# Depthwise convolution of a streaming encoder: elementwise accumulates replaced by column-tiled matmuls

### Which function is being tuned?

```
def conformer_conv(a, g, hist, conv_w, conv_b, ln_g, ln_b):
    u = a * jax.nn.sigmoid(g)
    ext = jnp.concatenate([hist, u], axis=1)          # 30 rows of history in front
    y = lax.conv_general_dilated(ext, conv_w[:, None, :], window_strides=(1,),
        padding='VALID', feature_group_count=C_CONV) + conv_b     # width 31, depthwise
    y = jax.nn.silu(layer_norm(y, ln_g, ln_b))
    return y, ext[:, ext.shape[1] - 30:]
```

### Which lines change?

The conv moves to TensorE. Each 128-channel tile is taken as four groups of 32 channels. SP copies `ext` by 32 DMAs per layer into two buffers `rep`, so that for each group the 128 partitions hold the same 32 channels four times, shifted by 0, 1, 2 and 3 columns. A stationary of 128 x 32 holds four taps of these channels on four diagonals; eight of them, at column offsets 0, 4, ... 28, cover 32 taps (the last is zero). So a tile is 8 x 4 matmuls of 318 columns in float32 (not the split format), the four groups writing rows 0, 32, 64 and 96 of one bank. GpSimd makes the stationaries `wconv` from the taps and an identity (four instructions of 1024 columns per layer). ScalarE copies the result from the bank, adds the bias and drops the 30 columns between the groups (`save_conv`); the LayerNorm then works on 288 columns instead of 318, its mean and variance one turn earlier. The accumulates, products and sums go. The conv weights are brought in the new order by eight DMAs into a cleared buffer, and 32 transposes. Some buffers move to make room.

```
             # SP
+            def replicate(b):
+                for j in range(4):
+                    for g in range(4):
+                        sp.dma_start(rep[b][QUAD * j:QUAD * (j + 1), g, :, :],
+                                     ext[QUAD * g:QUAD * (g + 1), 2 * b:2 * b + 2, j:j + SPAN]).then_inc(rep_in[b], 16)
...
                         for q in range(2):
                             load(q, u + 4 * i + 2 * q - 2, strip_view("w_out", m, 0, D, (2 * i + q) * STRIP))
+                        if i == 0:
+                            sp.wait_ge(u_ready, m + 1)
+                            sp.wait_ge(st_ready, m + 1)
+                            replicate(0)
+                            replicate(1)
...
             # ScalarE
+                def save_conv(ct):
+                    act.wait_ge(conv_done, 4 * m + ct + 1)
+                    for src, dst, n in ((0, 0, SEQ), (SAMPLE_AT, SEQ, DEC)):
+                        last = act.activation(y[:, ct * T + dst:ct * T + dst + n], bank(1 + 2 * (ct % 2), lo=src, n=n),
+                                              ACT.Identity, bias=par[:, cvec(0, m, ct):cvec(0, m, ct) + 1])
+                    last.then_inc(yc_saved, 1)
...
                     save_pT(n)
-                    products(7 + PROD_ITEM * n, 7 + PROD_ITEM * (n + 1))
+                    if n < CT:
+                        save_conv(n)
                     if n >= 1:
                         save_att(n - 1)
-                    if n == 7:
+                    if n == 6:
...
             # VectorE
-                conv(0, CONV_FIRST)
                 ropes(m, 5, [proj[:, (Q + k) * T:(Q + k + 1) * T] for k in range(4)], (4, 5, 6, 7))
-                conv(CONV_FIRST, CONV_EARLY)
                 ropes(m, 9, [proj[:, (K + k) * T:(K + k + 1) * T] for k in range(4)], (4, 5, 6, 7))
...
-                conv(CONV_EARLY, CONV_LATE)
                 softmax_max(0)
                 for n in range(10):
                     if n < 9:
                         softmax_max(n + 1)
                     softmax_norm(n)
-                    if n <= 6:
-                        conv(CONV_LATE + n * CONV_ITEM, CONV_LATE + (n + 1) * CONV_ITEM if n < 6 else len(DVE_STEPS))
                     if n == 6:
-                        dve.wait_ge(conv_ready, (m + 1) * len(DVE_STEPS))
-                        dve.wait_ge(pconv_ready, (m + 1) * POOL_SUMS)
-                        dve.tensor_tensor(yc[:, 2, :], yc[:, 2, :], yc2[:], ALU.add).then_inc(yc_ready, 1)
-                    if n == 7:
                         dve.wait_ge(mu_done, m + 1)
...
             # GpSimd
+            pool.memset(trow[:], 0.0).then_inc(trow_zero, 1)
+            pool.wait_ge(trow_zero, 1)
+            for l in range(DEPTH):
+                for j in range(4):
+                    n = len(range(j, TAPS, 4))
+                    pool.dma_start(trow[0:n, l, :, j, :],
+                                   ins["conv_w"][l, j:TAPS:4, :].rearrange("k (g c) -> k g c", c=QUAD)).then_inc(taps_in, 16)
...
+            def conv_weights(m, ct):
+                if 4 * m + ct >= 2:
+                    pool.wait_ge(conv_done, 4 * m + ct - 1)
+                n = (m * CT + ct) * 4 * TQ
+                eye = stack[:].rearrange("p (o c) -> p o c", o=1).to_broadcast([P, 4 * TQ, QUAD])
+                tap = tap4[:, n:n + 4 * TQ].rearrange("p (n o) -> p n o", o=1).to_broadcast([P, 4 * TQ, QUAD])
+                pool.tensor_tensor(wconv[:, ct % 2, :, :], eye, tap, ALU.mult).then_inc(wconv_ready, 1)
...
             # TensorE
+                def conv(ct):
+                    pe.wait_ge(rep_in[ct // 2], 256 * (m + 1))
+                    pe.wait_ge(wconv_ready, 4 * m + ct + 1)
+                    if ct < 2:
+                        pe.wait_ge(max_ready, 10 * m + ct + 1)
+                    else:
+                        pe.wait_ge(yc_saved, 4 * m + ct - 1)
+                    for q in range(TQ):
+                        for g in range(4):
+                            last = pe.matmul(bank(1 + 2 * (ct % 2), slice(QUAD * g, QUAD * (g + 1)), n=CO),
+                                             wconv[:, ct % 2, g * TQ + q, :],
+                                             rep[ct // 2][:, g, ct % 2, 4 * q:4 * q + CO], start=(q == 0), stop=(q == TQ - 1))
+                    last.then_inc(conv_done, 1)
...
                 logits(1)
+                conv(0)
                 for n in range(10):
                     turn(n)
                     if n < 8:
                         logits(n + 2)
+                    if n < 3:
+                        conv(n + 1)
                     if n >= 1:
                         values(n - 1)
-                    if n == 6:
+                    if n == 5:
                         conv_mean()
-                    if n == 8:
+                    if n == 7:
                         conv_var()
```

More of the change, by code:

```diff
@@ L56 @@
 U_LAYER = 2 * (U_UP + U_DOWN) + U_IN + U_OUT
[L57 to L66, removed]
+QUAD = P // 4
+TQ = (TAPS + 3) // 4
+GROUPS = CC // QUAD
+SPAN = CO + 4 * (TQ - 1)
 SPAN0 = (0, P, T - P)
@@ L140, in build @@
         par = sb("par", [P, 120])
-        taps = sb("taps", [P, DEPTH * CT * TAPS])
-        ext = sb("ext", [P, CT, EXT])
+        tap4 = sb("tap4", [P, DEPTH * GROUPS * TQ])
+        ext = sb("ext", [P, CT, EXT + 1])
         kiT = sb("kiT", [P, T])
@@ L537, in mixer @@
                 act.activation(proj[:, G * T:Q * T], proj[:, G * T:Q * T], ACT.Sigmoid).then_inc(sig_ready, 1)
[L539 to L556, removed]
+                def save_conv(ct):
[4 more added lines that the diff above has]
+                    last.then_inc(yc_saved, 1)
                 in_step(4, False)
-                products(0, 4)
                 in_step(5, False)
@@ L601, in save_att @@
                         act.activation(hh[:, 4 + hp, :], y[:, (4 + hp) * T:(5 + hp) * T], ACT.Copy).then_inc(hh_ready, 1)
-                products(4, 7)
                 softmax_exp(0)
@@ L680, in _ @@
             act.wait_ge(taps_T, 1)
-            act.activation(taps[:], bank(1, n=DEPTH * CT * TAPS), ACT.Copy).then_inc(par_ready, 1)
+            act.activation(tap4[:], bank(1, n=DEPTH * GROUPS * TQ), ACT.Copy).then_inc(par_ready, 1)
             for l in range(DEPTH):
@@ L1026, in _ @@
             dve.memset(epsc[:, 1:2], 4.0 * EPS)
+            dve.memset(ext[:, :, EXT:EXT + 1], 0.0)
             dve.memset(ext[:, :, 0:HIST], 0.0).then_inc(ms_ready, 1)
@@ L1089, in _ @@
                     step(u + 4, i)
[L1091 to L1097 removed]
+                conv_weights(m, 2)
+                conv_weights(m, 3)
                 step(u + U_IN + 4, 0)
@@ L1335, in mixer @@
                     last.then_inc(vrow_T, 1)
+                def conv(ct):
[11 more added lines that the diff above has]
+                    last.then_inc(conv_done, 1)
                 def conv_mean():
-                    pe.wait_ge(yc_ready, m + 1)
+                    pe.wait_ge(yc_saved, 4 * m + 4)
                     for ct in range(CT):
-                        last = pe.matmul(bank(1, n=CO), ones[:], yc[:, ct, :], start=(ct == 0), stop=(ct == CT - 1))
+                        last = pe.matmul(bank(1), ones[:], y[:, ct * T:(ct + 1) * T], start=(ct == 0), stop=(ct == CT - 1))
                     last.then_inc(mu_done, 1)
@@ L1345, in conv_var @@
                         pe.wait_ge(csq_ready, 4 * m + ct + 1)
-                        pe.matmul(bank(3, n=CO), ones[:], y[:, (ct % 2) * CO:(ct % 2 + 1) * CO], start=(ct == 0),
+                        pe.matmul(bank(3), ones[:], sq[:, ct % 2, :], start=(ct == 0),
                                   stop=(ct == CT - 1)).then_inc(csq_used, 1)
@@ L1477, in _ @@
             pe.transpose(bank(6, n=120), prow[:], ident[0:120, 0:120]).then_inc(par_T, 1)
-            pe.wait_ge(taps_in, 16)
+            pe.wait_ge(taps_in, 16 * 4 * DEPTH)
             pe.wait_ge(x_ready, 6)
-            for j in range(DEPTH * CT):
-                last = pe.transpose(bank(1, lo=TAPS * j, n=TAPS), trow[:, j * P:(j + 1) * P], ident[0:TAPS, 0:TAPS])
+            for n in range(DEPTH * GROUPS):
+                last = pe.transpose(bank(1, lo=TQ * n, n=TQ),
+                                    trow[:, n // GROUPS, n % GROUPS].rearrange("k j c -> k (j c)"), ident[0:TQ, 0:TQ])
             last.then_inc(taps_T, 1)
```

86 lines of the change are left out of this document (35 added, 51 removed).

### Where does the old version spend its time?

How to read it: one execution, slowest core, us unless ns; L and a number is a source line. 1 busy time by engine, 2 the same in 40 slices (tenths; PEclk the granted TensorE clock), 3 DMA queues, 4 the chain that set the end, 5 groups by cost and what they waited for, 6 DMA issues and landing times.

```text
span 1389.6 us, 24055 instructions
## 1 busy us (share of the span) xinstructions
PE 1266.4 (91%) x9033; PEld 1202.5 (87%) x9033; DVE 936.1 (67%) x1555; ACT 655.4 (47%) x1100; POOL 290.0 (21%) x214
## 2 busy tenths in 40 slices
PE   5999999999367899999989999999966689999998
PEld 4999999889255899999989999987964479999998
DVE  3766644779996676664476665466999957766543
ACT  3544444444365654444455444454335475544432
POOL 3000000546461610000020000035564425000000
PEclk9999999999757999999999999999985599999998
DMA  5454555523200435454535455553340023545451
GB/s 173 141 184 159 164 173 164 161 92 125 87 0 1 161 122 181 151 165 156 165 119 184 154 171 164 164 190 122 106 138 1 0 70 123 173 160 180 144 167 58
DMA packets 179540, 184.63 MB, mean 133 GB/s; under 512 B 6627, under 2 KB 174827, under 8 KB 179470
## 3 DMA queue, kind: packets, MB, share of 16 engines
q1 hardware_dynamic: 178030, 181.93, 40.6%
q0 software_dynamic: 1056, 1.62, 0.5%
q10 hardware_dynamic: 384, 0.13, 0.0%
HBM read 179.73 MB, written 3.93 MB: 132 GB/s over the span
## 4 chain that ended last, share of the span: by engine, by line
PE 68%; DVE 25%; ACT 3%; issue 3%; DMA 0%; DVEq 0%; SPq 0%; ACTq 0%
PE ps L1110 21%; PE ps L1112 20%; PE ps L1111 20%; DVE yc L950 6%; DVE score L866 2%; DVE acc L736 2%; DVE m L864 2%; DVE x L757 2%; DVE hl L722 2%; DVE upd L749 1%; DVE prob L981 1%; DVE prob L969 1%; DVE ropb L839 1%; PE ps L1340 1%; DVE proj L843 1%
## 5 line engine op out<-in xcount | busy, mean ns | idle before, releaser
L1110 PE MATMUL ps<-hh,wlo 128*128 128x288 f32 x1920 | 575.8, 300 | 19.2 <-DVE hl L722 10.1
L1111 PE MATMUL ps<-hl,whi 128*128 128x288 f32 x1920 | 567.6, 296 | 0.0
L1112 PE MATMUL ps<-hh,whi 128*128 128x288 f32 x1920 | 565.8, 295 | 0.0
L712 DVE TENSOR_TENSOR wlo<-raw,whi 128x1024 fp32r<-128x1024 f32 (+1 forms) x269 | 320.5, 1193 | 287.0 <-ACT whi L403 283.7
L403 ACT ACTIVATE whi<-raw 128x1024 fp32r<-128x1024 f32 (+1 forms) x336 | 347.4, 1035 | 236.5 <-PE ps L1112 213.2
L1110 PEld LDWEIGHTS ps<-hh,wlo 128*128 128x128 f32 x1920 | 361.2, 188 | 27.5 <-issue 14.2
L1112 PEld LDWEIGHTS ps<-hh,whi 128*128 128x128 f32 x1920 | 362.7, 189 | 0.0
L1111 PEld LDWEIGHTS ps<-hl,whi 128*128 128x128 f32 x1920 | 361.9, 188 | 0.6
L1050 POOL TENSOR_TENSOR wlo<-raw,whi 128x1024 fp32r<-128x1024 f32 x67 | 166.3, 2499 | 492.1 <-ACT whi L403 492.0
L1110 PE MATMUL ps<-ghi,wlo 128*128 128x288 f32 x704 | 208.4, 296 | 0.0
L1111 PE MATMUL ps<-glo,whi 128*128 128x288 f32 x704 | 207.7, 295 | 0.0
(11 more groups left out here) (202 smaller groups left out, 1186.5 us busy)
## 6 DMA issues: line engine op xcount, KB each, us to landing
raw<-in_ffn_w_up SPq DMA_DIRECT2D x88, 1024.0 KB, 5.1
raw<-in_ffn_w_down SPq DMA_DIRECT2D x32, 1024.0 KB, 5.1
raw<-in_w_in SPq DMA_DIRECT2D x24, 1024.0 KB, 5.2
raw<-in_ffn_w_down SPq DMA_DIRECT2D x16, 768.0 KB, 4.5
raw<-in_w_out SPq DMA_DIRECT2D x8, 1024.0 KB, 5.1
kc<-in_cache_k SPq DMA_DIRECT2D x2, 1024.0 KB, 8.1
vc<-in_cache_v SPq DMA_DIRECT2D x2, 1024.0 KB, 8.3
xrow<-in_x_prompt SPq DMA_DIRECT2D x1, 1024.0 KB, 5.4
```

The source lines that it names most:

```text
L712: dve.tensor_tensor(wlo[:, split_slot, 0:n, :], raw[:, raw_slot, 0:n, cols], whi[:, split_slot, 0:n, :].bitcast(F32), ALU.subtract).then_i ...
L1110: pe.matmul(out, wlo[:, slot, k, :], hi, start=start, stop=False)
L1111: pe.matmul(out, whi[:, slot, k, :], lo, start=False, stop=False)
L1112: return pe.matmul(out, whi[:, slot, k, :], hi, start=False, stop=stop)
```

### What were the times without the change?

| | |
|---|---|
| timed runs | 1392.57, 1393.87, 1399.64 us; median 1393.87 |
| span of the profiled execution | 1389.6 us, that is 4.3 under the median |
| busy | TensorE 1266.4 us (91%), its weight loads 1202.5, VectorE 936.1 (67%), ScalarE 655.4 (47%), GpSimd 290.0 (21%) |
| chain that ended last | TensorE 68%, VectorE 25%, ScalarE 3%, issue 3% |
| conv on VectorE, both layers | 116.2 us in 160 accumulates (L950), and 6 first taps (L946) |
| conv on ScalarE and GpSimd, both layers | 40.0 us of products (L554), 70.4 us of sums (L1097) |

### What happened to the run time?

New time over old: 0.973, so faster.

| | before | after |
|---|---|---|
| median of the runs | 1393.94 us (4) | 1355.2 us (4, 1354.37 to 1359.92) |
| ratio, 95% interval | 1 | 0.973 (0.9712 to 0.9749) |
| span of the profiled execution | 1389.6 us | 1352.6 us |
| gated product to logits, layers 0 and 1 | 30.6 us, 30.6 us | 22.1, 22.4 us |
| logits to reciprocal, layers 0 and 1 | 69.4, 70.2 us | 58.9, 58.9 us |

The kernel is 2.7% faster. The forecast was 1347 us; the change gave 37.0 us of span instead of 46.8.

What follows compares the result with a forecast made beforehand. Inside a mixer VectorE was taken to bound the chain, TensorE outside. 9.6 + 16.0 + 1.3 - 3.0 = 23.9 us a layer, 47.8 for both, less 1, gave span 1342.8 and median 1347 us; range 1333 to 1381, own case 1333 to 1366.

Steps and rivals of the forecast that it cites:

- Part 1: Ahead of the softmax: without VectorE's conv steps Q ropes end at 357, logits start at 364.4; 9.6 us gained (7 to 14).
- Part 2: Conv on TensorE: a block of 64 records, four tiles at once, takes 4.24 us; one at a time 17.0.
- the likeliest case: The forecast itself, four column tiles running at once in a conv block, 1347 us; chance 0.69.
- both slower ways of running the tiles: Rivals in the conv blocks: two tiles at a time, 8.5 us, 1381, chance 0.10; one at a time, 17, 1449, 0.10.
- Loads in the open: Rival in the conv blocks: weight loads wait for running matmuls, 4 us more a block, 1379 us; chance 0.03.
- Part 3: Ten softmax turns: logits to reciprocal 53.4 us at full clock, against 69.4 before; 16.0 us gained a layer.
- part 5: TensorE's clock in the softmax: full in blocks, two or three turns at half; 3 us lost a layer, bounds 0 and 12.
- Part 4: Tail from reciprocal to end: one SiLU instruction per tile instead of two; 1.3 us gained of 8.7.
- Part 6: Added copies, weight products and start: copies and products cost nothing, the longer start is charged 1 us.
- the rival on late copies: SP's copies at a quarter of the rate: second half 20 us late in each layer, 1387 us; chance 0.03.
- The sum: Both layers' gains less the start: 46.8 us off the span, to 1342.8; median 4.3 over it, 1347 us.

Runs made afterwards that it cites:

- e8: GpSimd's last four subtractions of the input steps moved behind the expansion of the last two weight blocks, against the changed kernel: 1337.3 us, ratio 0.958.
- the last run: Against the changed kernel, four GpSimd subtractions moved to VectorE in the softmax turns, and each layer's last two conv blocks cut in halves: 1329.6 us, ratio 0.955.
- late-block run: Last conv block of each layer issued in the fourth softmax turn instead of the third, against the changed kernel: 1351.0 us, ratio 0.970.

### Why was the prediction right, and where its sizes were off?

- *Part 1.* Right in its mechanism and in its size. The Q ropes ended at 356.98, placed at 357, and the logits started at 364.37, placed at 364.4. Counted from the end of `ext` the gain is 8.5 and 8.2 us in the two layers instead of 9.6. In layer 0 that is because `ext` ended 1.1 us earlier than before, while GpSimd's subtractions, for which the ropes wait, ended at 356.7 (356.9 before). What sets this time now is those subtractions: moved away alone (e8), they give another 9 us.
- *Part 2.* Right: 4.42 us for 4.24, so the likeliest case was the one that came, and both slower ways of running the tiles were then seen, at 7.7 and 14.1 us, by changing the order alone. Loads in the open fell with it: no block shows the 4 us more. The Trainium skill (TensorE: Matmul & The Clock Gate, Part 3, The mechanism) says that a load overlaps running matmuls only when the row groups differ, though the same section also lets a load into a background weight buffer run ahead. Here all tiles have all rows, and by the first rule a block would have taken some 8 us, an estimate from the earlier trace rows. The measured 4.42 decides against it for this case.
- *Part 3 with part 5.* 10.5 and 11.2 us gained in the two layers of the 13.0 forecast. **This is the term that was mis-sized, and in it the clock.** In layer 0 of the last run, where the turns, the mean and the variance all ran at 1.00, the stretch took 53.8 us, 1.38 of them a wait for copies: 52.4, where the sum at full clock had said 53.4. So full clock was priced 1.0 too high, and the low clock, taken at 3 us, cost 58.9 - 52.4 = 6.5, an estimate, since the last run differs from the change in more than the clock. The bounds, 0 and 12, held it. I took the stage behind the mean for what long matmuls do to the clock, and two or three turns for how long it lasts; it was three turns and most of the mean. The values of a sample turn (3.24 for 2.8) were off too: I halved a duration seen at half clock, but small matmuls do not halve.
- *Part 4.* The SiLU itself came as forecast: from the reciprocal to the end of ScalarE's last SiLU and split 7.6 us instead of 8.7, 1.1 gained in each layer for 1.3. Measured on to the first update behind the mixer (L749 before, L745 after), 1.0 is gained in layer 1 but 2.1 lost in layer 0. There ScalarE waited 3.26 us for a feed-forward load instead of 1.73, since the load was used 6.9 us after its issue (442.75 to 449.68) instead of 5.4, and a transpose group ran at low clock. Why the load took longer was not tried.
- *Part 6.* Nothing was charged for the copies and nothing was paid: the first block waited for VectorE. They are near the edge, though: with the logits 8 us earlier block 0 waited up to 1.38 us for them. The price of the rival on late copies was 4 us a layer too low by its own rows, 402 - 378 = 24 for 20. The end of the first `ext` came out 1.1 us earlier, where 1 later was charged for the start. That is not a gain of the change: in the runs whose start is the same it ends anywhere from 342.3 to 344.1 us.
- *The sum.* Start 2.1 better, `ext` to reciprocal 3.6 and 3.1 worse in the two layers, from there to the first update 3.4 and 0.3 worse, what is left 1.5 worse: 9.8 of the span, 8.2 at the median, which stood 2.6 above its span, not 4.3. Of the first two terms 1.1 is the same shift of `ext`, counted once for and once against. What is off is mostly the clock in both layers and the tail of layer 0; that the median stood nearer to its span was luck.

### What carries over to other kernels?

Work moved to TensorE on a chain of short matmuls is not priced by its own length: look at the granted clock of the stage, and ask what long matmuls do for it. Here 35 us of them cost 9, and why the clock holds is open. Where column tiles are to run side by side, let neighbours in program order go to different tiles; by order alone the gain can become a loss. When an engine's instructions cost five times their usual time beside another's, move the other's work, or give it to the engine that waits.

### What did the hardware show that I had not expected?

- The clock fell while TensorE had no idle time: 5.60 busy us of 5.60 at 1.00, then 8.80 of 8.80 at 0.51 (late-block run). What went before was short matmuls with their loads. Where it falls moved from kernel to kernel with the order of the work, and no run here settles the rule. It also moved within one kernel: the runs of e8 go from 1331.0 us at a mean clock of 0.989 to 1340.1 at 0.978.
- The four column tiles give 64 records in 4.4 us only in turn; tile by tile only the last four records of one tile run beside the first four of the next, and they take 14.1 us where single file would be 17.
- VectorE's one-operand multiplies wait for GpSimd as two-operand ones do: L948, on 128 x 2 elements, took 2.00 us for 0.17, and L957 4.63 for 0.55, where the prediction had that only for two operands in SBUF. The Trainium skill (SBUF — State Buffer, Who interferes with whom) says so for instructions of this kind in a mode with two ports, and that one of the two engines then waits for the other's whole instruction; the trace agrees, with one L957 for each of GpSimd's 2.3 us subtractions.
